# An eight-core block kernel: more weight slots, eight gate tiles ahead of the attention, transfers three at a time

## The edit

- The ring has 16 slots at first, of which the last two are lent for one use: the gain rows and the residual are fetched into their place after tile 48 and not ahead of the first own tiles. More slots join at tiles 33, 37 and 56.
- Gate tiles 0 to 7 are computed before the attention's scores and their sigmoid as well; tiles 8 to 15 stay behind the attention.
- From tile 9 to tile 64 the fetch of tile n waits until tile n - 3 has landed.
- All four orders of steps are new (TensorE's is shown in part, the others are left out).

```diff
@@ -101,7 +101,8 @@
 
 
 C0_4, C1_4 = 3, 7
-CHUNKS_AT, SCORES_AT, LAST_FROM = 25, 31, 50
+IN_FLIGHT, PACED = 3, W_FFN + 3 * KT
+KEYS_AT, MORE_AT, LAST_FROM, GAINS_AT = 33, 37, 56, 48
 
 
 
...
 ORDER_PE = order("""
-i0.A s0.F v3.V0 v2.VT i0.W1 v3.V1 i0.Y1 v3.V2 i0.W2 v3.V3 i0.Y2 s0.T0 s0.T1 s0.T2 i0.W3 v3.VT i0.Y3 s1.F s0.Z1 s0.Z
-i0.W4 o0.RQ i0.Y4 o1.RQ i0.W5 o2.RQ i0.Y5 o3.RQ i1.A o4.RQ o5.RQ o6.RQ o7.RQ o0.XG i1.W1 o0.TQ s1.T0 i1.Y1 s1.T1 s1.T2
-o0.TR i1.W2 s0.SA a0.QM i1.Y2 a0.Q01 i1.W3 s0.S s2.F i1.Y3 s1.Z1 s1.Z i1.W4 a0.Q23 i1.Y4 s2.T0 s2.T1 s2.T2 i1.W5 i1.Y5
-s1.SA i2.A s3.F i2.W1 s3.T0 s3.T1 s3.T2 i2.Y1 s1.S a0.C3 a0.C2 a0.C1 a0.C0 i2.W2 s2.Z1 s2.Z i2.Y2 a0.CM i2.W3 s2.SA
-s4.F i2.Y3 s2.S a0.O i2.W4 s3.Z1 g0.G i2.Y4 g1.G i2.W5 s3.Z s4.T0 s4.T1 i2.Y5 s3.SA g2.G s3.S i3.A g3.G g4.G g5.G
...
+i0.A s0.F v3.V0 v3.V1 i0.W1 v3.V2 i0.Y1 v3.V3 i0.W2 v2.VT i0.Y2 s0.T0 s0.T1 s0.T2 i0.W3 v3.VT i0.Y3 s0.Z1 s1.F s0.Z
+i0.W4 o0.RQ i0.Y4 o1.RQ i0.W5 o2.RQ i0.Y5 o3.RQ i1.A o4.RQ o5.RQ i1.W1 o6.RQ i1.Y1 o7.RQ i1.W2 o0.XG i1.Y2 s1.T0 o0.TR
+o0.TQ i1.W3 g0.G i1.Y3 g1.G i1.W4 g2.G i1.Y4 g3.G i1.W5 g4.G i1.Y5 g5.G i2.A g6.G g7.G s0.SA s1.T1 i2.W1 a0.QM s1.T2
+i2.Y1 a0.Q01 i2.W2 s0.S s2.F i2.Y2 s1.Z1 a0.Q23 i2.W3 s1.Z s2.T0 s2.T1 i2.Y3 s2.T2 s1.SA s1.S i2.W4 s3.F s2.Z1 s2.Z
+i2.Y4 s3.T0 s3.T1 s3.T2 i2.W5 i2.Y5 s2.SA a0.C3 i3.A s2.S s4.F a0.C2 i3.W1 i3.Y1 s3.Z1 s3.Z a0.C1 s4.T0 s3.SA i3.W2
...
+        late_slots = (free_b - free_a) // 4096
 
 
...
@@ -240,11 +243,14 @@
         att_end = cursor[0]
         vmeta = sb("v_meta", [P, 2, HD])
         mix_at = cursor[0]
+        at_at = cursor[0]
         at = sb("a_t", [P, PAIRS, TP])
         bt = sb("b_t", [P, PAIRS, TP])
+        kt_at = cursor[0]
         kt = sb("k_t", [P, PAIRS, TP])
         mix_end = cursor[0]
         vv = sb("v_t", [P, PAIRS, TP])
+        abkv = [nc.alloc_sbuf_tensor_at(n, [P, 2 * PAIRS, TP], F32, offset=a) for n, a in (("ab_t", at_at), ("kv_t", kt_at))]
         pc = sb("p_chunk", [P, PAIRS, NC_])
         km = sb("k_meta", [P, PAIRS, C])
...
@@ -310,10 +318,10 @@
         both_gains = sb("both_gains", [P, 512])
         x_gain = sb("x_gain", [P, 512])
         ztok = sb("z_tok", [P, 512])
-        sig_f = [sb(f"ffn_sig{i}", [P, 512]) for i in range(2)]
-        act_f = [sb(f"ffn_act{i}", [P, 512]) for i in range(2)]
+        sig_f, act_f = ([nc.alloc_sbuf_tensor_at(f"{n}{i}", [P, 512], F32, offset=a) for i, a in enumerate(at_)]
+                        for n, at_ in (("ffn_sig", (v_late_at, rs_tok_at)), ("ffn_act", (h_own_at, r_at))))
         actT = sb("act_t", [P, FT // 2, 2, OWN])
-        assert cursor[0] <= zs_at
+        assert cursor[0] <= turns_at
         cursor[0] = temp_end
 
...
@@ -337,13 +345,17 @@
 
 
         more = {
-            CHUNKS_AT: [(f"chunk{C0_4}", t[:, :, 0:4 * C]) for t in (at, bt, kt, vv)],
-            SCORES_AT: slots_in("scores", att_at, vtok_at) + slots_in("attention", vtok_at, att_end) + slots_in("attention", zs_at, zs_end),
+            KEYS_AT: slots_in("scores", att_at, vtok_at) + [("chunk1", t[:, :, 0:2 * C]) for t in abkv],
+            MORE_AT: slots_in("sums", zs_end, later_end) + [(f"chunk{C0_4}", t[:, :, 2 * C:4 * C]) for t in abkv]
+            + slots_in("attention", vtok_at, att_end) + slots_in("attention", turns_at, zs_end),
             LAST_FROM: [(f"chunk{C1_4}", t[:, :, 4 * C:8 * C]) for t in (at, bt, kt, vv)],
         }
 
+        lent = (len(ring) - 2, len(ring) - 1)
         queue, slot_of, before, users = list(range(len(ring))), [], [], {}
         for n in range(N_OWN):
+            if n == len(ring):
+                queue = [i for i in queue if i not in lent]
             if n in more:
                 queue = list(range(len(ring), len(ring) + len(more[n]))) + queue
                 ring += more[n]
@@ -361,10 +373,17 @@
 
             t, w = ring[slot_of[n]][1], own_width(n)
             if len(t.shape) == 3:
-                return t[:, :, 0:w // 2].rearrange("p (h a) n -> p h a n", h=2)
+                return t[:, :, 0:2 * w // t.shape[1]].rearrange("p (h a) n -> p h a n", h=2)
             return t[:, 0:2 * w].rearrange("p (h a n) -> p h a n", h=2, a=2)
 
-        cursor[0] = free_a + 4096 * late_slots
+        lent_until = max(users[i][-1] for i in lent) + 1
+        assert max(len(users[i]) for i in lent) == 1 and lent_until < W_OUT
+
+        def parts(n):
+            t = ring[slot_of[n]][1]
+            return t.shape[1] // 2 if len(t.shape) == 3 else 2
+
+        cursor[0] = free_a + 4096 * (late_slots - 2)
         gain = sb("gain_rows", [P, 2, 512])
         gain_last = sb("gain_last", [P, 512])
         resid = sb("resid", [P, 512])
@@ -493,17 +512,22 @@
                     sp.wait_ge(w_used, int(since[4:]) + 1)
                 elif since == "scores":
                     sp.wait_ge(mix_pe, upto(MIX_PE, "att", 0, "Q23"))
+                elif since == "sums":
+                    sp.wait_ge(mix_pe, upto(MIX_PE, "att", 0, "CM"))
                 elif since == "attention":
                     sp.wait_ge(mix_pe, upto(MIX_PE, "att", 0, "O"))
                 elif since.startswith("chunk"):
                     sp.wait_ge(mix_pe, upto(MIX_PE, "seq", int(since[5:]), "Z"))
+                if early_slots + IN_FLIGHT <= n < PACED:
+                    landed_in, at_ = own_landed(n - IN_FLIGHT)
+                    sp.wait_ge(landed_in, at_)
                 if n < W_FFN + 4 * KT:
                     src = w_own[n]
                 elif n < W_DOWN:
                     src = w_ffn2[n - W_FFN - 4 * KT]
                 else:
                     src = w_down[n - W_DOWN]
-                sp.dma_start(in_slot(n), src.rearrange("p (h a n) -> p h a n", h=2, a=2)).then_inc(own_in[slot_of[n]], 16)
+                sp.dma_start(in_slot(n), src.rearrange("p (h a n) -> p h a n", h=2, a=parts(n))).then_inc(own_in[slot_of[n]], 16)
 
             sp.dma_start(vcol[:, 0:NVEC], vecs).then_inc(vec_in, 16)
...
@@ -521,13 +545,14 @@
                     sp.dma_start(gup[:], gate_up).then_inc(gup_in, 16)
             for n in range(early_slots):
                 load_own(n)
-            n = early_slots
-            sp.wait_ge(w_used, N_IN)
-            for dst, src in ((gain[:, 0, :], gains[0]), (gain[:, 1, :], gains[1]), (gain_last[:], gains[2]),
-                             (resid[:], x_own)):
-                sp.dma_start(dst, src).then_inc(tail_in, 16)
-            for n in range(n, N_OWN):
+            for n in range(early_slots, N_OWN):
                 load_own(n)
+                if n == GAINS_AT:
+
+                    sp.wait_ge(own_used, lent_until)
+                    for dst, src in ((gain[:, 0, :], gains[0]), (gain[:, 1, :], gains[1]), (gain_last[:], gains[2]),
+                                     (resid[:], x_own)):
+                        sp.dma_start(dst, src).then_inc(tail_in, 16)
             sp.wait_ge(tail_dve, TAIL_DVE.index("down_res") + 1)
             for h in range(2):
                 sp.dma_start(out[:, 512 * h:512 * h + 512], resid[64 * h:64 * h + 64, :]).then_inc(stored, 16)
@@ -1204,7 +1229,7 @@
                 s, landed_at = own_landed(n)
                 pe.wait_ge(s, landed_at)
                 for h in range(2):
-                    mm = t_.matmul(psum[64 * h:64 * h + 64, b, 0:w].rearrange("p (a n) -> p a n", a=2), lhs,
+                    mm = t_.matmul(psum[64 * h:64 * h + 64, b, 0:w].rearrange("p (a n) -> p a n", a=parts(n)), lhs,
                                    in_slot(n)[:, h], start=first, stop=last)
                 mm.then_inc(own_used, 1)
 
@@ -1393,12 +1418,15 @@
                             mm.then_inc(w_used, 1)
                 if kind == "gate":
                     if n == 0:
+                        pe.wait_ge(mix_act, upto(MIX_ACT, "own", 0, "rT"))
+                    if n == KT:
                         pe.wait_ge(mix_act, upto(MIX_ACT, "att", 0, "o"))
                     own_unit(W_GATE_SB + n, 4 + n // KT, cur(n % KT), n % KT == 0, n % KT == KT - 1)
                 if kind == "own" and s in ("RQ", "XG"):
                     mm.then_inc(own_used, 1)
                 if kind == "att":
                     if s == "QM":
+                        pe.wait_ge(mix_act, upto(MIX_ACT, "gate", 0, "sig"))
                         pe.wait_ge(mix_act, last_of(MIX_ACT, "own", 0, ("rT", "xT", "q")))
                         pe.wait_ge(mix_zero, N_ZERO)
                         for q in range(PAIRS):

```

More of the change, by code:

```diff
@@ new lines @@
+i0.W4 o0.RQ i0.Y4 o1.RQ i0.W5 o2.RQ i0.Y5 o3.RQ i1.A o4.RQ o5.RQ i1.W1 o6.RQ i1.Y1 o7.RQ i1.W2 o0.XG i1.Y2 s1.T0 o0.TR
+o0.TQ i1.W3 g0.G i1.Y3 g1.G i1.W4 g2.G i1.Y4 g3.G i1.W5 g4.G i1.Y5 g5.G i2.A g6.G g7.G s0.SA s1.T1 i2.W1 a0.QM s1.T2
+i2.Y1 a0.Q01 i2.W2 s0.S s2.F i2.Y2 s1.Z1 a0.Q23 i2.W3 s1.Z s2.T0 s2.T1 i2.Y3 s2.T2 s1.SA s1.S i2.W4 s3.F s2.Z1 s2.Z
+i2.Y4 s3.T0 s3.T1 s3.T2 i2.W5 i2.Y5 s2.SA a0.C3 i3.A s2.S s4.F a0.C2 i3.W1 i3.Y1 s3.Z1 s3.Z a0.C1 s4.T0 s3.SA i3.W2
```

(32 more changed lines are left out.)

## The computation

```python
meta = jnp.broadcast_to(meta_tokens[None].astype(x.dtype), (B, N_META, D_MODEL))
h = jnp.concatenate([meta, x], axis=1)                       # 16 + 512 tokens, 1024 features
u = rms_norm(h, norm_mix_pre[l]) @ w_in[l]
u_sb, u_rw, gate_sb, gate_rw = jnp.split(u, cut, axis=-1)
sq, sk, sv = jnp.split(u_sb, 3, axis=-1)
o_sb = stick_breaking_attention(sq, sk, sv)                  # 8 heads of 64
u_rw = token_shift(u_rw, rw_shift_mu[l])
rr, rk, rv, rxw, rxa, rxg = jnp.split(u_rw, rw_cut, axis=-1)
o_rw = rwkv7_time_mix(rr, rk, rv, rxw, rxa, rxg, ...)        # a scan over the tokens, 8 heads of 64
merged = (jax.nn.sigmoid(gate_sb) * (o_sb @ w_branch_sb[l])
          + jax.nn.sigmoid(gate_rw) * (o_rw @ w_branch_rw[l]))
h = h + rms_norm(merged @ w_out[l], norm_mix_post[l])
f = rms_norm(h, norm_ffn_pre[l])
f = (jax.nn.silu(f @ w_ffn_gate[l]) * (f @ w_ffn_up[l])) @ w_ffn_down[l]
h = h + rms_norm(f, norm_ffn_post[l])
```

## Where the time went without the edit

| what | value |
|---|---|
| time, median of 2 runs | 375.17 us (374.98 to 375.36) |
| time of the profiled execution | 373.39 us, its slowest core's span 371.5 us |
| TensorE busy | 329.3 us, 4546 matmuls |
| VectorE, ScalarE, GpSimd busy | 195.2, 131.0, 56.9 us |
| granted TensorE clock, by core | 0.929 to 0.956 |
| HBM read | 69.96 MB |
| TensorE's instruction queue (q8) | 36 packets, 0.59 MB |
| from issue to landing, weight tiles | 8.9 to 18.2 us (medians of the groups) |

### Its profile

The page is one execution under the profiler, slowest core; times in us unless marked ns, Lnnn a source line. Parts: engine busy times, 40 slices in busy tenths (PEclk is TensorE's granted clock), DMA queues, the critical chain, the costliest instruction groups (busy, mean ns, idle before and its releaser), DMA issues.

```text
span 371.5 us, 10134 instructions; the slowest of 8 cores (364.2 to 371.5 us)
## 1 busy us (share of the span) xinstructions
PE 329.3 (89%) x4546; PEld 235.3 (63%) x4546; DVE 195.2 (53%) x318; ACT 131.0 (35%) x205; POOL 56.9 (15%) x74
## 2 busy tenths in 40 slices
PE   5899999999999987989699875679788999999994
PEld 5899999999998863577557544355654443334331
DVE  1988687979787653358977543526625030010001
ACT  4933283756666230058815113114210130001021
POOL 0041415141536540002101001100000000000000
PEclk9699999999999998989899997869769998898899
DMA  7992313122231379960000599955649999999991
GB/s 180 300 286 109 113 59 112 60 65 86 79 112 59 116 178 328 331 246 4 4 2 4 165 305 352 315 194 213 186 164 301 299 318 323 292 302 327 322 387 38
DMA packets 29819, 70.88 MB, mean 191 GB/s; under 512 B 3536, under 2 KB 13904, under 8 KB 29776
## 3 DMA queue, kind: packets, MB, share of 16 engines
q1 hardware_dynamic: 29776, 70.24, 58.7%
HBM read 69.96 MB, written 0.26 MB: 189 GB/s over the span
## 4 chain that ended last, share of the span: by engine, by line
PE 82%; issue 8%; DVE 5%; ACT 3%; DMA 1%; SPq 0%; DVEq 0%
PE psum L1136 26%; PE psum L1207 25%; PE psum L1229 17%; PE psum L1356 2%; DMA w_raw<-in_w_a 1%; PE psum L1416 1%; PE psum L1190 1%; DVE h_lo L857 1%; PE psum L1214 1%; PE psum L1359 1%; PE psum L1427 1%; PE psum L1181 1%; PE psum L1264 1%; DVE x_sq L862 1%; PE psum L1430 1%
## 5 line engine op out<-in xcount | busy, mean ns | idle before, releaser
L1136 PE MATMUL psum<-h_hi,w_hi 128*128 128x264 f32 x272 | 58.7, 298 | 4.7 <-DVE h_lo L857 4.1
L1136 PE MATMUL psum<-h_lo,w_hi 128*128 128x264 f32 x272 | 56.3, 289 | 0.0
L1136 PE MATMUL psum<-h_hi,w_lo 128*128 128x264 f32 x272 | 56.3, 289 | 0.0
L1136 PEld LDWEIGHTS psum<-h_hi,w_hi 128*128 128x128 f32 x272 | 43.6, 193 | 7.8 <-DVE w_lo L844 3.9
L1136 PEld LDWEIGHTS psum<-h_lo,w_hi 128*128 128x128 f32 x272 | 43.2, 193 | 0.0
L1136 PEld LDWEIGHTS psum<-h_hi,w_lo 128*128 128x128 f32 x272 | 43.1, 193 | 0.0
L844 DVE TENSOR_TENSOR w_lo<-w_raw,w_hi 128x1024 fp32r<-128x1024 f32 x17 | 23.2, 1364 | 17.7 <-ACT w_hi L646 17.7
L724 ACT ACTIVATE w_inv<-psum 128x512 f32<-128x512 f32 (+1 forms) x25 | 13.8, 552 | 50.4 <-PE psum L1229 50.1
L646 ACT ACTIVATE w_hi<-w_raw 128x1024 fp32r<-128x1024 f32 x17 | 17.9, 1055 | 32.1 <-PE psum L1136 27.1
L1229 PE MATMUL psum<-x_inv,aab 64*64 64x64 f32 x704 | 19.0, 236 | 7.9 <-issue 5.8
L955 DVE COPY_PREDICATED x_inv<-byte_masks,psum 128x512 f32<-128x512 uint8 (+1 forms) x20 | 13.5, 674 | 20.1 <-PE psum L1229 19.9
(11 more groups left out here) (303 smaller groups left out, 611.1 us busy)
## 6 DMA issues: line engine op xcount, KB each, us to landing
own_w_used<-in_w_own SPq DMA_DIRECT2D x30, 512.0 KB, 8.9
w_raw<-in_w_a SPq DMA_DIRECT2D x17, 512.0 KB, 3.6
own_w_attention<-in_w_own SPq DMA_DIRECT2D x14, 512.0 KB, 12.2
own_w_split<-in_w_own SPq DMA_DIRECT2D x13, 512.0 KB, 10.7
own_w_used<-in_w_down SPq DMA_DIRECT2D x7, 512.0 KB, 18.2
own_w_attention<-in_w_down SPq DMA_DIRECT2D x7, 512.0 KB, 15.7
own_w_used<-in_w_ffn SPq DMA_DIRECT2D x7, 384.0 KB, 10.1
x_feat<-in_xt_in SPq DMA_DIRECT2D x8, 264.0 KB, 7.3
```

Source lines behind the costliest of these rows:

```text
L1136: mm = t_.matmul(o, w[:, k * P:(k + 1) * P], xs[:, k, c0:c1], start=(k == 0 and i == 0), stop=(k == KT - 1 and i == 2))
```

## Expected

It took TensorE's waits for its own instructions, queued behind weight transfers, as the removable loss: 9 and 2 us of waits and 5 us of clock regained, 3 us lost, net 13 us, 375.2 to 362 us, 80% between 352 and 371.

## Timing with the edit

Run time went up by 0.7%.

| | before | after |
|---|---|---|
| time, median | 375.34 us (14 runs) | 378.05 us (15 runs) |
| ratio after to before | | 1.007 (95%: 1.0045 to 1.0094) |
| profiled execution, slowest core's span | 371.5 us | 375.7 us |
| granted TensorE clock, by core | 0.929 to 0.956 | 0.943 to 0.973 |
| TensorE's waits that end in "issue", mean of the 8 cores | 21.8 us | 12.2 us |

What follows compares the result with a forecast made beforehand.

Steps and rivals of the forecast that it cites:

- the last 72 us: From 300 us to the end, TensorE busy for 65.47 of 72 us: claimed to keep its length.
- The idle stretch: The 35 us before the span behind the attention, DMA share 0.01: claimed able to carry some ten to fifteen weight tiles.
- The waits of TensorE for nothing visible: TensorE's waits ending in "issue": 9 of 13 us to go between 205 and 265 us, 2 of 6 between 134 and 162.
- the attention stretch: The 35 us where VectorE is busy for 28.72 us: new waits of the same kind were to cost 3 us.
- The 5 us of work at a lowered clock: Behind the attention, clock 0.89 over the stretch: 5 us claimed to come back along with the waits.
- The reading that these waits come with full DMA engines: All long "issue" waits were said to lie where transfers fill the DMA engines, TensorE's instruction stream queueing behind them.
- the length of the queue: Instructions queue behind ten and more half-megabyte transfers; with three under way the queue was to be about 5 us, not 10 to 15.
- The rival of the forecast: Waits move into the attention stretch and early gates delay the scores: 10 us lost, 8 won behind, 377 us; no own chance.
- the rival's mechanism: In the attention stretch, dense with small matmuls: the waits follow the transfers there; with delayed scores, 10 us lost.

## Afterwards

### Why the prediction was wrong

The forecast was 362 us, 13 us faster; the kernel was 0.7% slower (378.05 to 375.34 us).

**The main cause: the end is set by the weight transfers, not by TensorE, once TensorE is early.** The forecast said that the last 72 us, with TensorE busy for 65 us of them, keep their length, because that busy time looked like TensorE's own limit. In the same 72 us the DMA engines had a share of 0.87, and from 300 to 362 us, until the last weights had nearly landed, 0.99: both were at their limit together. At 300 us the slowest core had 20.29 MB of weights left to fetch in the kernel before and 20.70 MB in the kernel after, which then came at 325 and 303 GB/s, to about 363 and 367 us. So TensorE began the feed-forward at 282.8 us in place of 296.8 us (mean of the cores), then waited 13.1 us for weight tiles where it had waited 0.8, and ended later. Two pairs of runs show it outright. With half of each of the 22 down tiles left unfetched (5.8 MB less, every matmul kept) the kernel after the change took 362.27 us, 4.1% less, and the kernel before, cut the same way, 370.23 us, 1.2% less. (In the traces those 1.2% go with a granted clock of 1.00 in place of 0.92 from 300 to 350 us; TensorE had hardly waited for transfers there, so they are not shown to come from the bytes.) And with the pacing taken out of the kernel after, TensorE came 9.5 us later to the feed-forward and on the slowest core used its last tile at 369.6 us, for 369.3 us with it.

**The idle stretch was to carry ten to fifteen more tiles.** Eight more tiles were fetched by 175 us, six of them into slots of the early gates, two into the two more slots of the ring; two slots of the early gates were lent ones, which take no further weight tile. Then the fetch queue, which issues in order, stood for 46.8 us at tile 31, whose slot held gate 8, still to be computed behind the attention. The DMA engines had been idle from 164 to 207 us before the change; after it they are from 175 to 225 us. The hole moved, it did not close. Letting the other slots join two tiles earlier brought the kernel to 372.15 us, 0.45% faster than before (ratio 0.9921 to 0.9989). That closes part of the hole; then the queue stands 25.5 us for a later step of the attention, and then the ring is full: the DMA share drops to 0.56 from 245 to 265 us. Beyond it more slots would be needed; that wasn't tried.

**The waits of TensorE for nothing visible were to fall by about half.** This held: from 21.8 to 12.2 us per core, and the lead at the feed-forward, 14 us, is the size of the forecast gain. Its terms came out otherwise. From 205 to 265 us 7.1 of 14.5 us went, where 9 of 13 were forecast, and the attention stretch lost 1.1 us in place of 3. The waits make 9.6 of the 14 us. The 5 us of work at a lowered clock between 205 and 265 us did not come back: the granted clock there rose from 0.89 to 0.91 only (mean of the cores), about 1 us of TensorE's busy time by my estimate. It rose from 0.93 to 0.97 in the 35 us on either side, some 2.6 us more by the same estimate.

The reading that these waits come with full DMA engines held for the long ones only. In both kernels, on all cores, every one of 2.7 us and more between 130 and 300 us lies at a DMA share of 0.7 or higher. But the kernel before has eleven of 1.0 to 2.4 us on its eight cores at a share under 0.3, one of them 2.39 us at 0.01. That the length of the queue makes them held in part. Pacing alone in the kernel before took them from 21.8 to 18.4 us only, without a change of time that can be told (373.19 us, ratio 0.9906 to 1.0018); taking the pacing out of the kernel after the change raised them from 12.2 to 18.6 us. The remaining 3 us between 21.8 and 18.6 came without pacing, with the new orders and gates; which of them did it wasn't separated.

**The rival of the forecast, losses of 10 us in the attention stretch against 8 won behind, did not come true, though its 377 us lie near the measured time.** TensorE was busy there for 30.14 of 35 us, for 29.81 before, with 18% more matmuls. But the transfers had hardly moved there (a DMA share of 0.15). In the run where the new slots join two tiles earlier they did (0.45 from 170 to 205 us), and the waits for nothing visible in that stretch rose from 1.2 to 4.5 us per core: the rival's mechanism exists, at under half of its size.

**Why slower and not just the same:** with the chunk slots given in runs of 1 KB in place of 512 bytes (and the later slots joining at tile 35 in place of 37) the kernel took 375.11 us, ratio 1.0014 (0.9978 to 1.0049), with no fewer bytes left at 300 us and a flow of 317 GB/s from 300 to 362 us in place of 303. So about 2 of the 2.7 us are probably the price of 6,144 more packets in a kernel that its transfers end; the two intervals just touch.

### What to carry to other kernels

When an engine seems to be the limit of the last stage, look at the transfers in the same rows and ask what they do if the engine comes early: compare the megabytes left at the start of that stage, not only the waits. A ring with one queue in order is as fast as its next slot; before counting on freed slots, find the first tile whose slot is not free, and who frees it. To test whether transfers set an end, leave bytes out and keep all the arithmetic, in the kernel before and in the kernel after, and read the granted clock beside the times: the 1.2% that the kernel before gained here is not accounted for by its waits.

### What the runs showed of the hardware

- TensorE's instruction stream came in 36 packets for 0.59 MB, 16.4 KB each, about 253 of its 9,092 instructions. The Trainium skill, page "Runtime: NRT & Kernel Launch", section "Instruction fetch mechanics", says that a sequencer refills its buffer through its own DMA queue in blocks of 16 KiB, which these packets agree with, and that the cost of crossing a block is mostly hidden. Here, with a DMA share of 0.99 from 225 to 245 us, TensorE stood for 5.03 us in the middle of equal matmuls, and over the span such waits came to 22.9 us on that core; some, up to 2.39 us, lie at idle DMA engines. So the waits are not mostly hidden in this kernel if they are that fetch, and the measurement decides. That the fetch of instructions is what it waits for is my reading; no record shows it directly.
- The depth of the weights' queue mattered little by itself: with three transfers under way in the kernel before, these waits fell from 21.8 to 18.4 us. The Trainium skill, page "DMA: Bandwidth & Descriptors", section "Queues, rings and completion order", says that each DMA engine takes turns between its queues packet by packet; by that rule a short queue beside the instructions' helps little, and the small change with pacing alone agrees, while the 6 us in the new order (18.6 to 12.2) are more than it would give.
- Three transfers of 512 KB under way were enough for the flow: from 130 to 170 us 285 GB/s per core without pacing and 284 with it (mean of the cores), and on the slowest core 20.59 and 20.70 MB left at 300 us.
- With the DMA engines full on all 8 cores (a share of 1.00 from 300 to 350 us) a core received 318 to 320 GB/s in the three kernels whose slots take 1 KB runs or longer, and 309 to 311 GB/s in the three where some slots take runs of 512 bytes.
